# Twenty of the 36 own-token projection blocks issued in attention and in the merges

**Profile.** One profiled execution on the slowest core, in us unless ns is written; L12 is line 12 of the kernel. 1 busy time (PEld: TensorE's weight loads), 2 busy tenths in 40 slices (PEclk: granted clock), 3 DMA queues, 4 the chain that ended last, 5 costly groups with the idle time before them and its releaser, 6 DMA issues.

```text
span 589.4 us, 9619 instructions; the slowest of 8 cores (581.5 to 589.4 us)
## 1 busy us (share of the span) xinstructions
PE 517.7 (88%) x3900; PEld 445.2 (76%) x3900; DVE 399.3 (68%) x665; ACT 221.7 (38%) x365; POOL 196.2 (33%) x138
## 2 busy tenths in 40 slices
PE   0399999989999999999947989999998997787976
PEld 0399998988888998899935878999998754444543
DVE  3865897871247657767978553499425299999995
ACT  3545415240452423441002322111312486666651
POOL 1541311311131113127973020000013295565674
PEclk9999999995999999999957975699898999988989
DMA  8805342342323343354100271400398899966400
GB/s 240 280 2 179 108 143 88 133 138 107 108 74 129 121 126 112 111 143 150 48 0 20 56 237 42 143 2 1 93 314 300 301 333 329 327 208 238 161 1 18
DMA packets 32144, 83.49 MB, mean 142 GB/s; under 512 B 12067, under 2 KB 12067, under 8 KB 32101
## 3 DMA queue, kind: packets, MB, share of 16 engines
q1 hardware_dynamic: 26072, 80.55, 41.7%
q10 hardware_dynamic: 5693, 1.15, 1.1%
q0 software_dynamic: 336, 1.18, 0.6%
HBM read 81.52 MB, written 1.36 MB: 141 GB/s over the span
## 4 chain that ended last, share of the span: by engine, by line
PE 44%; DVE 41%; issue 6%; ACT 5%; DMA 3%; ACTq 0%; SPq 0%; DVEq 0%; POOLq 0%
PE ps L594 12%; DVE mlp_lo L478 7%; PE ps L943 7%; DVE conv_out L1475 5%; PE ps L643 4%; DVE ff_conv L1787 4%; DVE ff_u_lo L1807 3%; DVE conv_out L449 2%; DVE tanh_out L445 2%; PE ps L874 2%; PE ps L898 2%; PE ps L847 2%; PE ps L690 2%; PE ps L856 2%; PE ps L909 2%
## 5 line engine op out<-in xcount | busy, mean ns | idle before, releaser
L549 POOL TENSOR_TENSOR w_lo<-ring,w_hi 128x1024 fp32r<-128x1024 f32 x24 | 59.1, 2463 | 168.8 <-ACT w_hi L1035 168.7
L594 PE MATMUL ps<-h_hi,w_hi 128*128 128x264 f32 x384 | 86.2, 307 | 1.5 <-POOL w_lo L549 1.5
L594 PE MATMUL ps<-h_lo,w_hi 128*128 128x264 f32 x384 | 79.6, 289 | 0.0
L594 PE MATMUL ps<-h_hi,w_lo 128*128 128x264 f32 x384 | 79.3, 289 | 0.0
L643 PE MATMUL ps<-h_own,ring 128*128 128x66 f32 (+1 forms) x576 | 69.7, 276 | 0.0
L594 PEld LDWEIGHTS ps<-h_hi,w_hi 128*128 128x128 f32 x384 | 61.0, 194 | 10.6 <-issue 5.0
L643 PEld LDWEIGHTS ps<-h_own,ring 128*128 128x128 f32 x576 | 69.0, 195 | 0.0
L594 PEld LDWEIGHTS ps<-h_lo,w_hi 128*128 128x128 f32 x384 | 61.3, 194 | 0.0
L594 PEld LDWEIGHTS ps<-h_hi,w_lo 128*128 128x128 f32 x384 | 60.9, 193 | 0.0
L478 POOL TENSOR_TENSOR mlp_lo<-ring,mlp_hi 128x1024 fp32r<-128x1024 f32 x10 | 24.9, 2495 | 101.8 <-ACT mlp_hi L1295 101.8
L1475 DVE SCALAR_TENSOR_TENSOR conv_out<-conv_in,prm,conv_out 128x528 f32<-128x528 f32 x48 | 47.6, 992 | 1.5
(11 more groups left out here) (275 smaller groups left out, 1078.9 us busy)
## 6 DMA issues: line engine op xcount, KB each, us to landing
ring<-in_w_units SPq DMA_DIRECT2D x86, 512.0 KB, 4.9
late<-in_w_units SPq DMA_DIRECT2D x8, 2048.0 KB, 10.8
m_mem<-in_w_units SPq DMA_DIRECT2D x4, 2048.0 KB, 9.8
v_mem<-in_w_units SPq DMA_DIRECT2D x4, 1536.0 KB, 9.9
x_in<-in_x_t SPq DMA_DIRECT2D x4, 528.0 KB, 8.2
x_t_blocks<-tri_solved SPq DMA_DIRECT2D x6, 96.0 KB, 3.7
sel_raw<-in_selects POOLq DMA_DIRECT2D x1, 512.0 KB, 10.0
small_raw<-in_w_small SPq DMA_DIRECT2D x1, 384.0 KB, 11.4
```

Of the source, the lines that this page charges most:

```text
L549: nc.gpsimd.tensor_tensor(w_lo[:, u % 2, :], ring[:, slot, :], w_hi[:, u % 2, :].bitcast(F32), ALU.subtract).then_inc(sem("w_lo"), 1)
L594: mm = nc.tensor.matmul(out[:, half, :], a(s, k), x[:, k, half * HL:(half + 1) * HL], start=start and n == 0, stop=stop and n == 2)
```

**Old kernel.**

| what | us |
|---|---|
| median of 3 runs (lowest to highest) | 594.15 (592.11 to 600.44) |
| span of the profiled execution (slowest of 8 cores) | 589.4 |
| spans of the 8 cores | 581.5 to 589.4 |
| TensorE busy | 517.7 (88%) |
| VectorE busy | 399.3 (68%) |
| ScalarE busy | 221.7 (38%) |
| GpSimd busy | 196.2 (33%) |

**Reference program.**

```python
proj = rmsnorm(h_res) @ w_in
fq, fk, fv, f_logit, gq, gk, gv, b_logit, a_logit, gz, gate_logit = split(proj)
y_a = fox_attention(rmsnorm(fq), rmsnorm(fk), fv, log_sigmoid(f_logit)) @ w_branch_a   # 8 heads of 64
gq, gk, gv = split(silu(causal_dwconv(concat(gq, gk, gv))))                            # 8 heads of 128
o_b = gated_delta_rule(l2norm(gq), l2norm(gk), gv, sigmoid(b_logit), g(a_logit))       # triangular systems by chunk
y_b = (rmsnorm(o_b) * silu(gz)) @ w_branch_b
gates = sigmoid(gate_logit)
h_res = h_res + (gates[0] * y_a + gates[1] * y_b) @ w_out
up = causal_dwconv(rmsnorm(h_res) @ w_up)
u_gate, u_val = split(up)
out = h_res + (silu(u_gate) * u_val) @ w_down
```

**Change tried.** The first 16 own blocks (fq, gq and the first four of z) stay in the key/value stretch, now one per unit. The other 20 are issued later: three at attention step 1, one at each of the steps 2 to 10, and one after each of the eight merge stages. They use banks 6 and 7, and the merges are moved to banks 2 to 5. ScalarE takes their banks at attention steps 2, 6 and 10 and at the end of each half of the merges. VectorE's three operations on z and the gates move from attention into the recurrence. The loads of the late blocks' weights come after those of the key/value stretch, and the two round trips of the solved systems are queued ahead of other loads than before. The exponentials of the decay are written to a gate's buffer, since that is free now.

```diff
@@ -74,6 +74,17 @@
 OWN_UNITS = ([("fq", b) for b in range(FOX_BLOCKS)] + [("gq", j) for j in range(HEADS)]
              + [("z", j) for j in range(HEADS)] + [("ga", j) for j in range(KD)] + [("gb", j) for j in range(KD)])
 OWN_GROUPS = len(OWN_UNITS) // BANK_BLOCKS
+EARLY_OWN = 16
+EARLY_GROUPS = EARLY_OWN // BANK_BLOCKS
+LATE_OWN = [("own", i) for i in range(EARLY_OWN, len(OWN_UNITS))]
+
+
+LATE_IN_HEAD = {1: 3}
+LATE_IN_HEAD.update({n: 1 for n in range(2, FOX_HEADS + 3)})
+HEAD_OWN = sum(LATE_IN_HEAD.values())
+
+
+HEAD_GROUPS = {2: EARLY_GROUPS, 6: EARLY_GROUPS + 1, 10: EARLY_GROUPS + 2}
 
 A_UNITS = KD * FOX_BLOCKS // KD
 POST = ([("a", n) for n in range(A_UNITS)] + [("b", j) for j in range(KD)] + [("out", j) for j in range(KD)]
@@ -90,7 +101,7 @@
 def window_schedule():
 
     steps = [("split", 0), ("split", 1), ("first", 0), ("stat_in", 0)]
-    own = [("own", i) for i in range(len(OWN_UNITS))]
+    own = [("own", i) for i in range(EARLY_OWN)]
     side = []
     side += [("k_root", 0), ("tok", 0)]
     side += [("k_norm", i) for i in range(HEADS - 1)] + [("head_g", 0)]
@@ -135,7 +146,7 @@
                     steps.append(("load", LOAD_AT.index((u, q))))
                 if 1 <= u and u + 1 < len(KV):
                     steps.append(("split", u + 1))
-            if u and (q == 1 or (q == 3 and u % 2)):
+            if u and q == 1:
                 own_step()
             if q == 1 and 2 <= u < HEADS + 2:
                 steps.append(("k_sum", u - 2))
@@ -147,7 +158,7 @@
                 steps.append(("k_sq", u - 1))
             if q == 3:
                 steps += early.get(u, [])
-            if q == 0 and u == FIRST_FK + 1:
+            if q == 0 and u == 3 * BANK_BLOCKS + 1:
                 steps.append(("q_silu", 0))
             if (u, q) >= (HEADS + 1, 2) and side:
                 side_step()
@@ -172,7 +183,7 @@
 SIDE_STEPS = [s for s in STEPS if s[0] in ("first", "k_root", "tok", "q_norm", "fq_norm", "k_norm", "fk_root", "fk_norm", "head_g", "head_b",
                                            "mats", "turn_v", "aqk")]
 SIDE_NO = {s: n for n, s in enumerate(SIDE_STEPS)}
-UNITS = [("kv" if s[0] == "split" else "own", s[1]) for s in STEPS if s[0] in ("split", "own")] + POST
+UNITS = [("kv" if s[0] == "split" else "own", s[1]) for s in STEPS if s[0] in ("split", "own")] + LATE_OWN + POST
 
 V_UNITS, M_UNITS = (n // UNIT for n in (NT * FOX_HEADS * FOX_DIM, 2 * NT * ITEM))
 V_306.00:314.00 8.00, 6.82 (x36) 5.49 (x35) 3.52 (x7) 1.04 (x3) 4.26 (x8) 0.70 0.00 1
314.00:322.00 8.00, 5.44 (x33) 3.88 (x32) 7.72 (x16) 1.89 (x6) 3.09 (x2) 0.72 0.12 34
322.00:330.00 8.00, 8.00 (x61) 6.35 (x59) 5.73 (x19) 3.20 (x9) 0.00 (x0) 0.85 0.01 2
330.00:338.00 8.00, 7.40 (x73) 6.16 (x71) 3.85 (x11) 2.91 (x8) 0.00 (x0) 1.00 0.40 79, M_306.00:314.00 8.00, 6.82 (x36) 5.49 (x35) 3.52 (x7) 1.04 (x3) 4.26 (x8) 0.70 0.00 1
314.00:322.00 8.00, 5.44 (x33) 3.88 (x32) 7.72 (x16) 1.89 (x6) 3.09 (x2) 0.72 0.12 34
322.00:330.00 8.00, 8.00 (x61) 6.35 (x59) 5.73 (x19) 3.20 (x9) 0.00 (x0) 0.85 0.01 2
330.00:338.00 8.00, 7.40 (x73) 6.16 (x71) 3.85 (x11) 2.91 (x8) 0.00 (x0) 1.00 0.40 79 = RING, RING + 1
@@ -263,7 +274,7 @@
             q_in = sb(mixing, "q_in", [P, HEADS, Q_IN])
             q = sb(mixing, "q", [P, HEADS, OWN])
             q_g = sb(mixing, "q_g", [P, HEADS, OWN])
-            e_own = q_in[:, :, 0:OWN]
+            e_own = gate[0]
             decay_own = sb(mixing, "decay_own", [T, HEADS, OWN])
             nf_hl = sb(mixing, "nf_hl", [P, L], F32R)
             g_hl = sb(mixing, "g_hl", [2 * R_GRP, L], F32R)
@@ -407,6 +418,9 @@
             else:
                 engine.wait_ge(sem("w_lo_mlp"), ON_VECTOR.index(m) + 1)
 
+        def own_bank(group):
+            return (4 if group < EARLY_GROUPS else 6) + group % 2
+
         def input_low(engine, ops, k):
 
             engine.wait_ge(sem("n1_hi"), k + 1)
@@ -501,9 +515,9 @@
 
             at = 0
             for n, (place, units) in enumerate(LOADS):
-                if POST[2] in units:
+                if LATE_OWN[HEAD_OWN - 2] in units:
                     from_lanes(0)
-                if POST[RING] in units:
+                if LATE_OWN[HEAD_OWN + 2] in units:
                     from_lanes(1)
 
                 for last in LAST_THERE[n]:
@@ -648,10 +662,12 @@
                 group, j = divmod(i, BANK_BLOCKS)
                 if j == 0 and group >= 2:
                     pe.wait_ge(sem("own_taken"), group - 1)
+                if group == EARLY_GROUPS and j == 0:
+                    pe.wait_ge(SIDE_FREE, len(SIDE_STEPS))
                 wait_loaded(pe, ("own", i))
                 wide = OWN_UNITS[i][0] == "gq"
                 w = Q_IN if wide else OWN
-                own_products(ps[:, 4 + group % 2, j * w:(j + 1) * w], ("own", i), h_own[:, :, Q_IN - w:], KD
+                own_products(ps[:, own_bank(group), j * w:(j + 1) * w], ("own", i), h_own[:, :, Q_IN - w:], KD
                              ).then_inc(UNIT_USED, 1)
 
             def k_sum(i):
@@ -793,15 +809,16 @@
             pe.wait_ge(sem("nf_split"), 2)
             pe.wait_ge(sem("mask_r"), 3)
             pe.wait_ge(sem("fq_head"), 2)
-            pe.wait_ge(sem("own_taken"), OWN_GROUPS)
+            pe.wait_ge(sem("own_taken"), EARLY_GROUPS)
+            late = iter(LATE_OWN)
+
             for n in range(FOX_HEADS + 3):
                 if n < FOX_HEADS:
                     scores(n)
                 if n == 0:
                     aqk(0)
-                if n == 3:
-
-                    pe.wait_ge(SIDE_FREE, len(SIDE_STEPS))
+                for _ in range(LATE_IN_HEAD.get(n, 0)):
+                    own(next(late)[1])
                 if 0 <= n - 2 < FOX_HEADS:
                     turn_probs(n - 2)
                 if 0 <= n - 3 < FOX_HEADS:
@@ -834,7 +851,7 @@
                     at = slice(i * TB, (i + 1) * TB)
                     nc.tensor.matmul(ps[B0, 2 + n % 2, at], merge_mx[B1, n % 2, at], x_t_blocks[B1, half, q, :],
                                      start=True, stop=True)
-                    mm = nc.tensor.matmul(ps[B1, 4 + n % 2, at], x_t_blocks[B1, half, q, :], merge_mx[B1, n % 2, at],
+                    mm = nc.tensor.matmul(ps[B1, 2 + n % 2, at], x_t_blocks[B1, half, q, :], merge_mx[B1, n % 2, at],
                                           start=True, stop=True)
                 mm.then_inc(sem("change_second"), 1)
 
@@ -844,7 +861,7 @@
                     pe.wait_ge(sem("mx_third"), n)
                 for i, half, q, c, j in systems_of(n):
                     bank, at = divmod(i, MERGE // 2)
-                    mm = nc.tensor.matmul(ps[B2, 6 + bank, at * 2 * TB:(at + 1) * 2 * TB], m_t[B01, half, c, j, B2],
+                    mm = nc.tensor.matmul(ps[B2, 4 + bank, at * 2 * TB:(at + 1) * 2 * TB], m_t[B01, half, c, j, B2],
                                           inv[B01, half, q, :], start=True, stop=True)
                 mm.then_inc(sem("seen_third"), 1)
 
@@ -862,6 +879,8 @@
                 for stage in (seen_by_second, merge_second, seen_by_third, merge_third):
                     for k in range(HALF_MERGES):
                         stage(half * HALF_MERGES + k)
+                    own(next(late)[1])
+            pe.wait_ge(sem("own_taken"), OWN_GROUPS)
             pe.wait_ge(sem("inv_t"), 2 * TBLOCKS)
             pe.wait_ge(sem("merged"), 2 * len(MERGES))
 
@@ -1143,13 +1162,16 @@
                 act.wait_ge(UNIT_USED, (group + 1) * BANK_BLOCKS)
                 blocks = slice(j, j + BANK_BLOCKS)
                 w = Q_IN if what == "gq" else OWN
-                src = ps[:, 4 + group % 2, 0:BANK_BLOCKS * w]
+                src = ps[:, own_bank(group), 0:BANK_BLOCKS * w]
                 if what in ("fq", "gq"):
                     mm = nc.scalar.copy(flat((fq if what == "fq" else q_in)[:, blocks, :]), src)
                 elif what == "z":
                     nc.scalar.activation(flat(o_raw[:, blocks, :]), src, ACT.Copy, scale=0.5)
                     mm = nc.scalar.activation(flat(z[:, blocks, :]), src, ACT.Tanh, scale=0.5)
                 else:
+                    if what == "ga":
+
+                        act.wait_ge(sem("q_g"), 1)
                     mm = nc.scalar.activation(flat(gate[what == "gb"][:, blocks, :]), src, ACT.Tanh, scale=0.5)
                 mm.then_inc(sem("own_taken"), 1)
 
@@ -1243,6 +1265,8 @@
                     exponentials(n)
                 if 0 <= n - 2 < FOX_HEADS:
                     take_turned(n - 2)
+                if n in HEAD_GROUPS:
+                    own_take(HEAD_GROUPS[n])
             act.wait_ge(sem("weighed"), FOX_HEADS)
             nc.scalar.copy(flat(fox_o), ps[:, 5, 0:FOX_BLOCKS * OWN]).then_inc(sem("fox_taken"), 1)
 
@@ -1262,6 +1286,7 @@
                                              by_system(ps[rows, 2 + n % 2, 0:MERGE * size].rearrange(
                                                  "p (q t) -> p q t", t=size)), ACT.Copy, scale=-1.0
```

(21 more changed lines are left out.)

**Forecast.** TensorE was taken as full in the key/value stretch, VectorE also from about 274 us. Saving 23 us less 18 (12 attention, 5 merges, at most 1 recurrence) gave about 5 to 6 us faster: 588 us, range 573 to 603.

**After the run.** Run time went up by 5.0%.

With the change the kernel takes 620.69 us (median of 4 runs, 620.28 to 628.49) against 593.13 us for the kernel before in the same rounds (588.03 to 600.44). The ratio is 1.0497, 95% interval 1.0417 to 1.0577: slower. The profiled execution has a span of 618.8 us, again on core 4, so the two traces can be laid side by side. Some executions of a program on all eight cores fall into a second, slower state; ratios and intervals here are taken over the others, and so they are not quite the quotients of the medians.

The account below looks back on a forecast made before the run.

Parts of the forecast that it names:

- the term of plus 5 for the merges: Merges: eight blocks cost 13.8 us at full clock, less about 3 us idle filled and some 6 us from higher clock.
- the 23 us saved in the key/value stretch: Key/value stretch: of 34.6 us of own blocks moved out, 23 us are saved when attention starts.
- VectorE as the limit from 274 us on: End of key/value stretch: VectorE is full, 11.52 of 12 us, and the chain of waits runs through its triangular solves.
- a side step's round trip: Key/value stretch: the trip over ScalarE and VectorE, estimated about as long as a quarter unit's 1.65 us plus one side step.
- nearly all 24 us of the 14 blocks: Key/value stretch: the 14 blocks removed ahead of about 274 us give 24 us.
- The 12 us in attention: Attention: twelve blocks cost 20.8 us at full clock, less 6 us idle filled and 3 us from higher clock: plus 12.
- the 1 us forecast: Recurrence: it gains three VectorE operations, at most plus 1 us.
- The way to the other side: Key/value stretch latency-bound, saves only 12 us; merges at 0.50, eight blocks about 25 us; about 615 us; over 2% slower: 0.17.

**Why the prediction was wrong.**

The forecast was 588 us, from 23 us saved in the key/value stretch, 12 us added in attention, 5 us in the merges and 1 us in the recurrence. Measured were 620.69 us.

**The main cause: eight blocks stand where TensorE runs at half clock.** From some 3 us behind their start to their end, the merges have a granted clock of 0.50, the lower of its two levels (1.2 of 2.4 GHz), before the change and after it. A block of 1.73 us in the key/value stretch takes 3.61 us there; the eight sum to 28.1 us, and the merges grow from 32.4 to 61.9 us. With these eight blocks alone put back into the key/value stretch the kernel took 591.54 us, level with before (ratio 1.0006, 0.9977 to 1.0035). With the same eight blocks issued in one run at a granted clock of 1.00, just ahead of the merges and with their weights in time, they took 14.51 us on every core and the kernel 602.36 us.

**The step that failed there** was the term of plus 5 for the merges: eight blocks at the price of full clock, 13.8 us, less 3 us of idle time that they would fill, less some 6 us that they would give back by holding the clock up. None of the three held. They cost 28.1 us; TensorE idles 2.8 us in the merges after as before; and nothing came back, since a merge stage of 5.24 us takes 5.24 us with blocks around it, while the second stage, which had run at 0.98, takes 1.1 us more. Together that is plus 29.4 in place of plus 5. The clock falls in the first block behind the first merge stage (2.78 us, between the two prices) although TensorE is busy throughout, and in no run did it rise before the merges were over. Eight blocks in one run between the halves of the merges kept TensorE busy for 27.40 of 27.40 us and the clock stayed at 0.50. The Trainium skill, page "TensorE: Matmul & The Clock Gate", section "Part 1: The HAM clock gate", says that the default state is throttled and that activity releases the throttle. That run does not agree: the engine was active throughout, and the throttle was not released.

**The second step that failed: the 23 us saved in the key/value stretch were 13.0 us.** TensorE was full there, but other engines were nearly as full, and without the blocks it waits for them: its idle time up to attention grew from 39.1 to 55.7 us. Of these 16.6 us more, 5.1 are waits for VectorE's copies of the values, which it makes between its solves, 3.3 for ScalarE's squares, 3.0 for the low weight parts from GpSimd, and 2.7 for VectorE's results in side steps. At one sum over squared keys, early in the stretch, three fewer blocks had been issued and TensorE came only 0.52 us earlier, since it waited 3.67 us for ScalarE and then ran at half clock. In the last 52 us it idles for 18.3 us, against 8.7 us before. Eight blocks put back into the last eight units left the start of attention at 286.8 to 289.4 us, against 285.7 to 292.5 us without them: they were free there. The forecast had seen VectorE as the limit from 274 us on, and by an estimate it took a side step's round trip over ScalarE and VectorE for about as long as TensorE's own work around it, so that little of it would show. It had not counted the other waits, and took nearly all 24 us of the 14 blocks that it counted ahead of 274 us for a gain. In the trace of before 32 of the 36 blocks start ahead of that time, so 16 of the moved ones stand there, worth 27.7 us, and the term missed by more than it seems. That the other engines' pace cost these 10 us is read from the waits; only for the last eight units did a run test it.

**The 12 us in attention were right, and by the mechanism forecast**: 48.4 us in place of 36.6, +11.9, for twelve blocks of 20.8 us. Idle time fell from 5.8 to 0.5 us, and the granted clock was 0.98 in place of 0.84. But this only uses up what the key/value stretch gave: with the twelve blocks in attention and the eight in the key/value stretch the kernel is where it was.

**The recurrence** and all behind it came to +1.1 us, as the 1 us forecast; no run took that term apart.

**The way to the other side had been named**: 12 us saved in the key/value stretch and a clock of 0.50 in the merges, where eight blocks cost about 25 us, for about 615 us. That is what happened. Its own terms (12 saved; 12, 25 and 1 added) come to 26 us more, near 620 us, and not to 615. The trace of before spoke for it: the clock was 0.50 with TensorE busy 29.18 of 32 us, so being busy did not raise the clock there, and nothing in that trace showed that own blocks would.

With the 20 blocks cut to one tile of eight, and so most of their TensorE time left out, the kernel took 589.88 us in one run, level with before. On its slowest core TensorE then came to the blocks before their weights, idled 2.97 us, and ran at half clock behind that wait. What the kernel would take with these weights in time was not tried.

**What to carry to other kernels.**

Price moved TensorE work at the granted clock of the place that it moves to, not of the place that it leaves: if the rows of the new place show 0.50 with the engine busy, take double (1.73 us became 3.61 us here), and do not count on the moved work to lift the clock. Before you count what a full TensorE gives back, look for the engines that are nearly as full beside it, and for the waits that it does not show only because it comes late itself. When work is moved, its loads move in their queue too: check what stands ahead of them there.

**What was not expected of the hardware.**

A short wait can halve the clock for long. In the run of eight blocks just ahead of the merges, four cores waited 1.12 to 3.51 us for weights and then took 18.54 to 20.75 us for the remaining six blocks; the other four ran all eight in 14.51 us, and the spans of the two groups differ by 13 us or more. On the core that waited 3.51 us the clock was 0.50 from the first block behind the wait. On the one that waited 1.51 us it was 0.85 over the next 3.5 us and 0.50 after that, although TensorE was busy throughout. It stayed at 0.50 to the end of the merges. With the loads put in another order no core waited, and all eight cores ran the blocks at 1.00. Not every such wait does this: in the changed kernel TensorE waits 1.62 us for VectorE at 214 us, and the granted clock is 1.00 from 213 to 226 us.

The same blocks hold a clock of 1.00 that they find (14.8 us at 1.00) and did not raise one of 0.50 (27.40 us at 0.50). In the recurrence it does rise: 0.50 over the first 3.9 us, 0.94 over the next 13.8 us. What the recurrence has that raises it was not tried.
